# A hybrid encoder step: modulation products on four column strips, small states turned and stored in rows

## The edit

The weights come in 24 blocks of two 128-row slices by 2048 columns (2 MB, 8 KB rows). Each block feeds eight matmuls: four column strips of the array, at PSUM partitions 0, 32, 64 and 96, each with 512 columns of its own. Four blocks make one round of 2048 outputs; one copy of 98 partitions and four transposes turn it. The first round's blocks are all loaded at once. The loops over the four passes are unrolled. In B the frames and normaliser columns are collected in `keep`, turned once after the last head, and stored by four DMAs in rows of 512 bytes; the memory stores stay.

```diff
-            def ada_products(ring, m, half, bank_, copied, loads):
...
-                for k in range(half * KD // 2, (half + 1) * KD // 2):
-                    last = nc.tensor.matmul(psum[0:2, bank_, 0:256], silu_c[:, k], ring[u][:, k, :],
-                                            start=(k == 0), stop=(k == KD - 1))
...
+            def ada_products(part, n, bank_):
+
+                for k in range(2):
+                    for u in range(4):
+                        last = nc.tensor.matmul(psum[32 * u:32 * u + 2, bank_, 0:512], silu_c[:, 2 * n + k], part[:, k, 512 * u:512 * u + 512],
+                                                start=(n == 0 and k == 0), stop=(n == 3 and k == 1))
+                last.then_inc(ada_done, 1)
+
+            def ada_transposes(r, bank_):
+
+                pe.wait_ge(ada_copied, r + 1)
+                for v in range(4):
+                    last = tr(psum[:, bank_, 128 * v:128 * v + 98], ada_row[0:98, 128 * v:128 * v + 128], ident[0:98, 0:98])
                 last.then_inc(ada_t, 1)
...
+        def ada_unit(t, i):
+
+            return 5 * t + i // 4 if 1 <= i < 21 and i % 4 == 1 else -4
...
+            def ada_part(n):
+
+                c, k = (n // 4 % 3) * 2 * D, 2 * (n % 4)
+                return ada[n // 12][:, k:k + 2, c:c + 2 * D]
+
+            def ada_load(u0, u1):
+
+                for u in range(u0, u1):
+                    sp.wait_ge(ada_done, u + 3)
+                    sp.dma_start(ada_m[u % 2][:, :, :], ada_part(4 + u)).then_inc(ada_loaded[u % 2], 16)
+
+            for n in range(4):
+                sp.dma_start(ada_s[n][:, :, :], ada_part(n)).then_inc(ada_first[n], 16)
...
-            with pe.Fori(0, 2) as j:
-                for par in range(2):
-                    t = j * 2 + par
-                    pe.wait_ge(ada_copied, t * 10 + 10)
...
+            for t in range(4):
+                pe.wait_ge(ada_got, one(1 + 5 * t // 4))
+                act_tile("qa", t, (plan["qa"][0] + t) % 2, h)
+                pe.wait_ge(evac_act, t * 3 + (CREDIT + plan["qa"][2] + 3))
+                attention("A", t, q_a, k_a, cache_akt, v_tok, v_tok[:, NBLK + 1:NBLK + 2, :],
+                          lambda i, t=t: ada_fill(t, i), lambda: None)
...
-                    for name, c in (("pb_conv", TP), ("sb_conv", UW - 3)):
-                        dst = O[name][0, 0].rearrange("j f -> f j")
-                        f0 = hd * 128 + i * W_B
-                        pool.dma_start(dst[f0:f0 + 128, :], u_in[i][:, c:c + 3]).then_inc(conv_stored, 16)
...
+            pool.wait_ge(keep_read, 1)
+            for i, (name, n) in enumerate((("pb_conv", "pb_n"), ("sb_conv", "sb_n"))):
+                pool.dma_start(O[name][0, 0].rearrange("j (c p) -> (j c) p", p=128), keep_t[24 * i:24 * i + 24, :]).then_inc(state_st, 16)
+                pool.dma_start(O[n][0, 0], keep_t[48 + 4 * i:52 + 4 * i, :]).then_inc(state_st, 16)
```

More of the change, by code:

```diff
@@ L135, in build @@
         assert F0 + 12 * T <= 229368, F0
-        ada_row = at("ada_row", [2, 4, 256], F0)
+        ada_row = at("ada_row", [128, 512], F0)
         MX = R1 + 2 * HB_
@@ L194, in build @@
         prm2_in = at("prm2_in", [128, 128], XT + (NBLK + 1) * D * 4 + 512)
-        ADB = KD * 256 * 4
-        ada_s = [at(f"ada_s{u}", [128, KD, 256], YF + ADB * u) for u in range(4)]
-        ada_m = [at(f"ada_m{u}", [128, KD, 256], (YF, R1 + HB_ // 2)[u // 2] + ADB * (u % 2)) for u in range(4)]
+        ADB = 2 * 2 * D * 4
+        ada_s = [at(f"ada_s{n}", [128, 2, 2 * D], (YF, YF + ADB, B0, B0 + ADB)[n]) for n in range(4)]
+        ada_m = [at(f"ada_m{slot}", [128, 2, 2 * D], (YF, R1 + HB_ // 2)[slot]) for slot in range(2)]
         y_out = [at(f"y_out{p}", [128, D], R1 + 4096 * p) for p in range(2)]
@@ L213, in build @@
         mem_in = state("mem_in", [128, H_B, 128])
-        mem_out = state("mem_out", [128, 2, 132])
+        mem_out = state("mem_out", [128, 2, 128])
         cols = state("cols", [128, NBLK + 1, 3, H_B])
         sel = state("sel", [36, H_B, 128])
+        keep = state("keep", [128, 56])
+        keep_t = state("keep_t", [56, 128])
         aend_h = state("aend_h", [128, NBLK + 1])
@@ L253, in build @@
         ada_copied, ada_t = sem("ada_copied"), sem("ada_t")
-        ada_loaded = [sem(f"ada_loaded{i}") for i in range(4)]
+        ada_first = [sem(f"ada_first{n}") for n in range(4)]
+        ada_loaded = [sem(f"ada_loaded{slot}") for slot in range(2)]
         xt_done, xt_act, xt_dve = sem("xt_done"), sem("xt_act"), sem("xt_dve")
@@ L278, in build @@
         cols_t, cols_ok = sem("cols_t"), sem("cols_ok")
-        conv_in, conv_done, conv_stored = sem("conv_in"), sem("conv_done"), sem("conv_stored")
+        conv_in, conv_done = sem("conv_in"), sem("conv_done")
         nm_done, arg_done, exp_done = sem("nm_done"), sem("arg_done"), sem("exp_done")
@@ L287, in build @@
             "ms9", "rt9", "hn_done", "hT_done", "og_done", "oh9", "ol9"))
-        memT_done, memT_read, n_copied, state_st = sem("memT_done"), sem("memT_read"), sem("n_copied"), sem("state_st")
-        mstate_ok, conv_free, state_free = sem("mstate_ok"), sem("conv_free"), sem("state_free")
+        memT_done, memT_read, kept, state_st = sem("memT_done"), sem("memT_read"), sem("kept"), sem("state_st")
+        mstate_ok, state_free, keep_read = sem("mstate_ok"), sem("state_free"), sem("keep_read")
         yt_done, yt_read, y_st = sem("yt_done"), sem("yt_read"), [sem("y_st0"), sem("y_st1")]
@@ L356, in o_slice, with x_bank @@
             return (slice(it, it + 1) if isinstance(it, int) else bass.ds(it, 1)), slice(128 * p, 128 * p + qrows(p))
+        def ada_unit(t, i):
+            return 5 * t + i // 4 if 1 <= i < 21 and i % 4 == 1 else -4
         def one_of(i, first=0):
             return slice(first + i, first + i + 1) if isinstance(i, int) else bass.ds(i + first, 1)
+        def x_bank(half, k):
+            return ((0, 1), (2, 6))[half][k % 2]
         def head_cols(c):
@@ L420, in _ @@
             w_ab = view(I["w_in_ab"][0])
[L421 to L429, removed]
+            def ada_part(n):
[7 more added lines that the diff above has]
+                sp.dma_start(ada_s[n][:, :, :], ada_part(n)).then_inc(ada_first[n], 16)
             for i, c in enumerate((COL_KA, COL_VA)):
                 load(i, i, plain(w_ab, i, slice(c, c + 128), KD))
-            ada_load(ada_s, 0, 1, 0)
             sp.wait_ge(rev_built, 2)
@@ L463, in _ @@
             q_tile(1)
-            ada_load(ada_m, 0, 0, 8)
+            ada_load(0, 2)
             q_tile(2)
-            ada_load(ada_m, 0, 0, 12)
             q_tile(3)
-            with sp.Fori(1, 3) as q:
-                ada_load(ada_m, 0, q, 12)
-            ada_load(ada_m, 1, 3, 12)
+            ada_load(2, 8)
             gates_tile()
-            with sp.Fori(4, 6) as q:
-                ada_load(ada_m, 1, q, 12)
+            ada_load(8, 12)
             head_tile(0, 0)
-            with sp.Fori(6, 9) as q:
-                ada_load(ada_m, 1, q, 12)
+            ada_load(12, 20)
             with sp.Fori(0, H_B - 1) as hd:
@@ L553, in _ @@
             nc.gpsimd.memset(ones[:, :], 1.0).then_inc(const_done, 1)
-            pool.sem_inc(conv_free, 1)
             pool.sem_inc(state_free, 1)
@@ L588, in _ @@
             pool.dma_start(O["sb_m"][0].rearrange("b h -> h b"), row["m"][:, T - 1:T]).then_inc(stored, 16)
-            def conv_stores(hd):
-                for i in range(2):
-                    pool.wait_ge(evac_act, hd * 12 + (CREDIT + plan["heads"][2] + 3 * (i + 1)))
-                    for name, c in (("pb_conv", TP), ("sb_conv", UW - 3)):
-                        dst = O[name][0, 0].rearrange("j f -> f j")
-                        f0 = hd * 128 + i * W_B
-                        pool.dma_start(dst[f0:f0 + 128, :], u_in[i][:, c:c + 3]).then_inc(conv_stored, 16)
-                pool.wait_ge(conv_stored, hd * 64 + 64)
-                pool.sem_inc(conv_free, 1)
-            def state_stores(hd):
-                pool.wait_ge(memT_read, one(hd + 1))
[L602 to L607, removed]
-                pool.sem_inc(state_free, 1)
[L610 to L614, removed]
+            for hd in range(H_B):
+                pool.wait_ge(memT_read, one(hd + 1))
+                for i, name in enumerate(("pb_c", "sb_c")):
+                    dst = O[name][0, 0].rearrange("h v k -> v h k")
+                    pool.dma_start(dst[:, hd:hd + 1, :], mem_out[:, i, :]).then_inc(state_st, 16)
+                pool.wait_ge(state_st, hd * 32 + 32)
+                pool.sem_inc(state_free, 1)
+            pool.wait_ge(keep_read, 1)
+            for i, (name, n) in enumerate((("pb_conv", "pb_n"), ("sb_conv", "sb_n"))):
+                pool.dma_start(O[name][0, 0].rearrange("j (c p) -> (j c) p", p=128), keep_t[24 * i:24 * i + 24, :]).then_inc(state_st, 16)
+                pool.dma_start(O[n][0, 0], keep_t[48 + 4 * i:52 + 4 * i, :]).then_inc(state_st, 16)
+            pool.wait_ge(state_st, 32 * H_B + 64)
```

(122 more changed lines are left out.)

## The program it belongs to

```python
mod = jax.nn.silu(c) @ W['w_ada'][i] + W['b_ada'][i]          # (2 groups, 6 * 1024) per layer, 48 MB of weights in all
sh1, sc1, gt1, sh2, sc2, gt2 = jnp.split(mod, 6, axis=-1)
h = rmsnorm(x, g[0]) * (1 + sc1) + sh1
y, st = mixer_ab(h) if i % 2 == 0 else mixer_c(h)             # attention A beside the matrix memory B; or attention C
x = x + gt1 * rmsnorm(y, g[1])
h = rmsnorm(x, g[2]) * (1 + sc2) + sh2
x = x + gt2 * rmsnorm(swiglu(h), g[3])
# states of B that are outputs: the last 3 frames before the convolution (3, 1024),
# and per head the memory (4, 128, 128) and its normaliser (4, 128), for both groups
```

## Where the time went without the edit

| | |
|---|---|
| profiled execution | 3290.27 us, span 3288.7 us |
| TensorE busy | 2953.5 us (90%) |
| VectorE / ScalarE / GpSimd busy | 1243.1 / 1005.3 / 150.0 us |
| modulation products, L786, at the start / in attention A | 30.1 / 150.4 us |
| DMA | 201.92 MB, 25740 packets under 512 B |

### Profiler output for the unedited kernel

The page is one execution under the profiler, slowest core; times in us unless marked ns, Lnnn a source line. Parts: engine busy times, 40 slices in busy tenths (PEclk is TensorE's granted clock), DMA queues, the critical chain, the costliest instruction groups (busy, mean ns, idle before and its releaser), DMA issues.

```text
span 3288.7 us, 51842 instructions
## 1 busy us (share of the span) xinstructions
PE 2953.5 (90%) x18673; PEld 2685.8 (82%) x18673; DVE 1243.1 (38%) x2551; ACT 1005.3 (31%) x1970; POOL 150.0 (5%) x169
## 2 busy tenths in 40 slices
PE   6998989979499999999949988998958999999996
PEld 3644589869499999999947777775858999999996
DVE  3343344432723232322473333344263323232336
ACT  4433333322411212121344444444333111112123
POOL 2000000000200000000020000100020000000000
PEclk9999999979699999999969999998979999999998
DMA  9554334431011111111112111110201111111111
GB/s 299 156 171 145 98 33 32 31 68 46 13 47 50 42 47 40 55 33 58 39 67 67 42 54 48 52 48 20 79 26 32 38 51 39 51 45 45 51 32 66
DMA packets 279515, 201.92 MB, mean 61 GB/s; under 512 B 25740, under 2 KB 270164, under 8 KB 278964
## 3 DMA queue, kind: packets, MB, share of 16 engines
q1 hardware_dynamic: 271748, 166.31, 19.8%
q0 software_dynamic: 7600, 33.43, 2.9%
HBM read 181.49 MB, written 23.44 MB: 62 GB/s over the span
## 4 chain that ended last, share of the span: by engine, by line
PE 85%; DVE 5%; issue 4%; ACT 3%; DVEq 1%; DMA 1%; POOL 0%; SPq 0%; ACTq 0%; POOLq 0%
PE psum L696 24%; PE psum L697 23%; PE psum L698 23%; PE psum L786 5%; PE psum L840 3%; PE psum L865 2%; PE psum L852 2%; DVE x L1673 2%; DVE norm_buf L1630 1%; ACT w_hi L1169 1%; DVE diag L1621 1%; DVEq L1683 1%; PE psum L821 1%; PE psum L754 1%; DVE w_lo L1569 1%
## 5 line engine op out<-in xcount | busy, mean ns | idle before, releaser
L696 PE MATMUL psum<-h_hi,w_hi 128*128 128x352 f32 x3240 | 1078.9, 333 | 57.8 <-issue 16.2
L697 PE MATMUL psum<-h_lo,w_hi 128*128 128x352 f32 x3240 | 1050.4, 324 | 7.2 <-issue 7.2
L698 PE MATMUL psum<-h_hi,w_lo 128*128 128x352 f32 x3240 | 1050.5, 324 | 0.0
L696 PEld LDWEIGHTS psum<-h_hi,w_hi 128*128 128x128 f32 x3240 | 617.2, 190 | 82.7 <-issue 38.4
L697 PEld LDWEIGHTS psum<-h_lo,w_hi 128*128 128x128 f32 x3240 | 618.9, 191 | 10.2 <-issue 10.2
L698 PEld LDWEIGHTS psum<-h_hi,w_lo 128*128 128x128 f32 x3240 | 616.8, 190 | 0.0
L1569 DVE TENSOR_TENSOR w_lo<-w_raw,w_hi 128x1024 fp32r<-128x1024 f32 x231 | 282.4, 1225 | 680.8 <-ACT w_hi L1169 680.8
L1169 ACT ACTIVATE w_hi<-w_raw 128x1024 fp32r<-128x1024 f32 x231 | 242.5, 1053 | 343.4 <-PE psum L698 342.1
L696 PE MATMUL psum<-ff_hi,w_hi 128*128 128x352 f32 x1056 | 341.9, 324 | 3.6 <-DVE w_lo L1569 3.6
L698 PE MATMUL psum<-ff_hi,w_lo 128*128 128x352 f32 x1056 | 341.4, 323 | 0.0
L697 PE MATMUL psum<-ff_lo,w_hi 128*128 128x352 f32 x1056 | 341.4, 323 | 0.0
(11 more groups left out here) (295 smaller groups left out, 3161.4 us busy)
## 6 DMA issues: line engine op xcount, KB each, us to landing
ada_m<-in_w_ada SPq DMA_DIRECT2D x40, 1024.0 KB, 5.2
w_raw<-in_w_ffn_gate SPq DMA_DIRECT2D x88, 192.0 KB
w_raw<-in_w_ffn_up SPq DMA_DIRECT2D x88, 192.0 KB
w_raw<-in_w_ffn_down SPq DMA_DIRECT2D x112, 128.0 KB
w_raw<-in_w_in_c SPq DMA_DIRECT2D x48, 192.0 KB
x<-x_spill POOLq DMA_DIRECT2D x2, 4224.0 KB, 13.3
ada_s<-in_w_ada SPq DMA_DIRECT2D x8, 1024.0 KB, 11.4
w_raw<-in_w_ffn_down SPq DMA_DIRECT2D x128, 64.0 KB
```

Of the source, the lines that this page charges most:

```text
L696: nc.tensor.matmul(out, w_hi[:, slot, k], hi[:, k, c], start=(k == 0), stop=False)
L697: nc.tensor.matmul(out, w_hi[:, slot, k], lo[:, k, c], start=False, stop=False)
L698: last = nc.tensor.matmul(out, w_lo[:, slot, k], hi[:, k, c], start=False, stop=(k == kt - 1))
```

## Measured

The edit saved 3.6% of the run time.

The change takes the kernel from 3292.67 us (median of four, 3289.43 to 3301.02) to 3174.65 us (3171.41 to 3175.51): a ratio of 0.9636, 95% interval 0.9617 to 0.9655, 118 us less.

The account below looks back on a forecast made before the run. TensorE was taken to set the pace in the even layer's attention passes, VectorE and its exchange with ScalarE after the change; 3291 - 50 - 8 - 4 + 4 gave about 3232 us, range 3192 to 3272.

Parts of the forecast that it names:

- Four strips: Even layer's attention passes: modulation products run on four strips side by side, 320 instructions needing about 35 us instead of 150.
- What bounds A afterwards: Even layer's attention passes: VectorE and its exchange with ScalarE set the pace; attention share from about 195 to 145 us.
- The stores: Stores by elements lie off TensorE's path; 4 us saved for fewer stalls.
- The start: Start of the kernel: all eight megabytes queued at once, loads and products no longer throttling each other, 8 us saved.
- The counterweight: Where TensorE idles its clock falls; 4 us taken off the saving.

## Review

### Why the prediction was wrong: the strips right, the stores' cost taken as nothing, three terms too small

The measured saving is 59 us more than the forecast one. By the stages some 28 of them lie at the stores of the small states, 16.5 in attention A and 13 in attention C.

**Four strips, right.** The forecast took 150 us of modulation products in attention A to about 35, from two half-width strips that overlapped in the trace (its 54 ns between them are 53). They do run four at a time: a unit's sixteen instructions of 512 columns take 1.90 us, twenty units 38, and 7.04 us a unit with all of them on one strip. This is the main cause of the measured 118 us: with the strips kept and the stores put back as they were the kernel took 3219.5 us, 2.3% or about 75 us less than before, which is what A (66.5) and the start (8.0) gave in the trace. With one strip, all else as in the change, it took 3283.0 us, 108 us more than the change. It agrees with the Trainium skill, TensorEngine Tiling (Array Packing), "Key Properties", by which different tiles execute matmuls in parallel; its "Theoretical Speedup" allows up to 4 times, and the measured factor is 7.04 / 1.90 = 3.7.

**What bounds A afterwards: right engine, term too small.** The forecast held that VectorE and its exchange with ScalarE would set the pace, and counted 50 us for the stage; it gave 66.5 (300.6 to 234.1). Two steps of that estimate failed. The query projections, 80 us of the 276 in its sum, were read as three groups of 27 us; those are the three lines of one projection's matmuls, which overlap (0.32 us each, 0.16 apart), and from first to last matmul all projections in that window take 41 us. So attention's share was about 235 us and not 195. And the 145 us that it was to keep were a guess at gaps, not read from a row: without its projections the stage takes about 174 us after the change, against 236 before. The step after the change is 3.94 us per block, with a unit of products in it or without. The products are off the path, and TensorE has 50 idle us in the stage.

**The stores, the step that failed.** "The stores by elements lie off TensorE's path; I count 4 us." The head stage, in which the convolution frames and normaliser columns were stored 4 bytes at a time, gave 32.2 us (263.3 to 231.1), and with the row stores alone, products as before, the kernel took 3260.0 us, 1.0% less. None of TensorE's waits ends on a store, before or after. What was there stood in the trace of before, in TensorE's waits from the heads' start to the first output matmul, 416 to 723 us:

```profile
PE psum L696 <- issue: 10.4, 3, 7.4
PE psum L965 <- issue: 10.3, 2, 7.8
PE psum L697 <- issue: 7.2, 2, 4.6
```

These are 27.9 us under "issue", for which the profile names no releaser. At L965 the kernel does have a wait, for VectorE's decay arguments; VectorE finished them 0.1 us earlier and had begun them late, after idle time without a named releaser of its own ("remote"). Of the 17.6 us at L696 and L697, 14.6 lie inside a projection, whose matmuls have no wait between them. Two of these stops:

```profile
447.52 0.32 PE L698 MATMUL psum<-h_hi,w_lo 128*128 128x352 f32 x1
455.26 0.45 PE L696 MATMUL psum<-h_hi,w_hi 128*128 128x352 f32 x1 [7.42 <-issue]
458.26 0.51 PE L697 MATMUL psum<-h_lo,w_hi 128*128 128x352 f32 x1 [2.54 <-issue]
458.57 0.49 PE L698 MATMUL psum<-h_hi,w_lo 128*128 128x352 f32 x1
458.86 0.49 PE L696 MATMUL psum<-h_hi,w_hi 128*128 128x352 f32 x1
```

L697 waits for nothing that L696 hasn't waited for. After the stop the matmuls start 0.29 us apart instead of 0.16, at a granted clock of 0.50 instead of 1.00 (1.2 and 2.4 GHz), which adds to its price. VectorE stopped in the same stretch, though what it waits for, TensorE's turned gate columns, was done at 445.3 us, and started within 0.2 us of TensorE:

```profile
458.41 0.58 DVE L1845 TENSOR_SCALAR cols<-psum 128x32 f32<-128x32 f32 x6 [10.51 <-remote]
```

The DMA view of 437 to 461 us, just after a head's frames were issued, shows the neighbour:

```profile
DMA packets 1147, 0.58 MB, mean 24 GB/s; under 512 B 44, under 2 KB 1146, under 8 KB 1146
...
q1 hardware_dynamic: 1146, 0.56, 97.8%
q8 instruction: 1, 0.02, 0.6%
```

Sixteen engines are busy for 98% of the stretch at 24 GB/s: 210 of the weight tiles' packets take over 0.5 us each, where after the change they take 30 ns on average in the heads. The one packet of the instruction queue begins at 456.5 us, 33 us after the one before it, inside the second stop. So the frames, written 4 bytes at a time, hold up what else the DMA engines carry, and in the same stretches TensorE and VectorE stand still.

Which store did it is measured: frames alone by elements 3215.3 us, normaliser columns alone 3176.7, neither 3174.7. That slow weight tiles are not enough is measured too: frames by elements that were issued after the convolution, out of another tile, and that nothing waited for until the last head was done cost 6 us, within the noise, with weight packets nearly three times as slow as after the change. So it is a matter of when the frames are issued, of the next head's wait for them, or of the tile that they come from; these were not parted. What the engines wait for in the stops stays open. A late instruction packet fits by the coincidence in time, but three things speak against it as the whole cause: with the unwaited frames a packet came 33.9 us after the one before, and TensorE had no stop under "issue"; with the frames put back alone, two stops ended before the late packet began; and VectorE and ScalarE stopped too. No run delayed the instructions alone.

By the Trainium skill, DMA: Bandwidth & Descriptors, "Rules for kernel authors", a strided last dimension becomes one descriptor per element, and its "Specifications" put the smallest transfer at full rate at 512 B, with a read-modify-write below. No run here shows descriptors or the read-modify-write; what the trace shows agrees: the four stores in rows of 512 bytes landed in 1.5 to 1.6 us each, and the DMA share of the stage fell from 0.48 to 0.14.

**The start: the number right, by luck.** Eight us were forecast because all eight megabytes are queued at once and no longer throttled by the products; the first projection does begin at 69.7 instead of 77.7 us. But with the same loads and all products on one strip it began at 77.8 us. So the larger loads alone gave none of these 8 us; they came with the four strips. What ends last there with four strips is the chain of normalisation on GpSimd, VectorE and ScalarE, no longer the products.

**Attention C, not forecast.** 13 us come from a stage that the change doesn't touch. A part can be seen: two stops of ScalarE under "issue", 8.2 us, which TensorE then waits out at the transposed cache keys. ScalarE's waits in attention C, before:

```profile
ACT L1519 <- issue: 8.2, 2, 4.4
```

With the row stores alone they are there too (8.9 us); in the six kernels with the new products and unrolled passes they are missing, the one-strip kernel included. So they go with the code of that part and not with its speed; which line of it does it was not tried. Besides, the granted clock of the stage was 0.99 before and 1.00 after, and near the stage's end 0.88 against 0.91 in a stretch of 100 us.

**The counterweight.** The forecast took 4 us off the saving for a lower clock. The granted clock of A did fall, from 0.98 to 0.91, with TensorE now idle for 50 of 234 us; in the heads it rose from 0.95 to 0.98, where the same matmuls take 4.5 us less. The net effect was not measured by itself.

### What to carry to other kernels

A matmul with two stationary columns left room for three more beside it here: four strips of columns with streams of their own did the same columns in 1/3.7 of the time. The saving ends where the stage's next loop begins, so read that loop's step before you size the gain, and don't add up the busy times of lines whose matmuls overlap. A transfer by elements can cost time although no wait of TensorE ends on it: look for idle time under "issue" inside a run of instructions that has no wait, for other engines that stop at the same time, and at a DMA share near one beside a low GB/s. Size such a term by adding up those stops and the half-clock stretch behind each, not by the bytes of the store.

### What the runs showed of the hardware that was not expected

Sixteen stores of frames, 24 KB in all, cost 41 us of kernel time when issued as soon as their buffers were filled, and a time within the noise when issued after the convolution and left unwaited. While they ran, TensorE and VectorE stood still together, once for 10 us, with no releaser that the profile names. And a stage 1300 us later lost two stops of ScalarE, 8.2 us, in the kernels with the new products and unrolled loops.
